# Order of two tables' row gathers in a mixture-of-experts stage: in turns, or four and four

## The chip, the cores and the metric

The kernel runs on one core of a Trainium2 chip. The metric is the device time of one execution in microseconds (us); the kernel before took 6220.4 us, the median of three executions (6211.05 to 6234.05).

## The reference, cut to what matters

Two layers of a hybrid trunk are computed for 128 prompt tokens and 512 sample tokens. Each layer is a token mixer (three recurrent branches, a merge, a residual) and then an expert layer, `_peer`, which the change touches. For each block of 128 tokens it does this:

```
qry = (xb @ wq).reshape(128, 8, 2, 64)             # 8 heads
s1, i1 / s2, i2 = top 16 of the scores of both halves
top_s, top_pos = top 16 of the 16 x 16 sums        # 16 experts per head and token
idx = i1 * 128 + i2 at top_pos
gate = softmax(top_s)
u = take(u_tab, idx);  act = gelu(dot of each u row with xb)
v = take(v_tab, idx);  out = sum over heads and experts of gate * act * v row
```

`u_tab` and `v_tab` have 16384 rows of 1024 float32 numbers per layer. With 8 heads and 16 experts a block needs 128 rows of each table for every token. There are five blocks: one of the prompt (block 0) and four of the sample (blocks 1 to 4).

## The kernel before, in words

Tokens lie on the 128 partitions. One **gather** is one indirect DMA that GpSimd (POOL) issues (`gather`, L2686): for each of the 128 tokens of a block it fetches one row of 4 KB, in all 512 KB, into one of 24 slots of on-chip memory (`ring`, each 128 x 1024). The row numbers are read from the on-chip tile `peer_idxs`. A block needs 128 gathers of u and 128 of v.

A u row is used by VectorE (DVE): `dot` (L2148) multiplies it with the block's 128 x 1024 activations and sums, one instruction of 128 x 1024. A v row is added up either by TensorE (PE), in `add_pe_row` (L1402, four matmul instructions per row, with a diagonal matrix of coefficients that ScalarE (ACT) makes at L1802), or by DVE, in `add_dve_row` (L2124). DVE adds four of the 16 rows of a head in block 1 (numbers 1, 5, 9 and 13, `DVE_ROWS`); all other sample rows are PE's.

The gathers of the four sample blocks form one list, `STREAM` (L614 to 622), and POOL issues it in that order. It runs over 33 **periods** n = 0 to 32. In period n the 16 u rows of head n (of the 32 heads of four blocks) come, and, in turns with them, the 16 v rows of head n - 1: u0 v0 u1 v1, and so on. Period 0 has u rows alone, period 32 v rows alone. A slot is chosen for each place of the list when the program is built: the slot taken longest ago among those that are open in that period (`OPEN`). 14 slots are open in periods 0 to 5, 10 in periods 6 to 8, 12 in 9 and 10, 14 in 11 to 15, and 22 from 16 on. Which slot a place gets hangs on the place and the period, not on the table. Before a gather POOL waits until the row that lay in the slot before was used (`need_slot`): for a u row until its dot is done, for a v row until PE or DVE has added it. POOL takes the list strictly in order, so one late slot holds up every later gather.

DVE works through the dots in order too (`head_of_dots`, L2583): dot i of head n, then, where they fall due, pieces of the softmax, after dot 2 the coefficients of head n - 1 (`head_coefs`, which wait for ACT's gelu), after dots 3, 7, 11 and 15 one DVE row of head n - 1 (in block 1), and then two steps of the routing (top-k and index work) of head n + 2. In periods 0 to 6 the last merge of the mixer (group B) goes on beside the stream, on PE, ACT, DVE and, at fixed places (`MERGED_AT`), POOL. In periods 7 to 10 DVE and PE also do residual and layer norm of that group (`aside` on DVE, `mix_product` on PE), and SyncE loads the weights for it. In periods 17 and 25 DVE finishes a block.

Ahead of the stream, block 0's gathers run beside the mixer; they do not come from `STREAM`. Block 0's v rows are added by DVE (`add_row`, L2167), one instruction of 128 x 1024 each.

Of the kernel before, what the change touches and what calls it, by code (L numbers as in the profile page):

```python
# [38 lines left out]
TOPK = 16  # L39
# [116 lines left out]
def trunk_program(nc, A, plan, debug=None):  # L156
    ctx = ExitStack()
    with ctx:
# [455 lines left out]
        PERIODS = [(e, r) for e in range(1, NB) for r in range(R_HEADS)]  # L614
        STREAM = []
        for n in range(len(PERIODS) + 1):
            for i in range(TOPK):
                if n < len(PERIODS):
                    STREAM.append((n, PERIODS[n][0], 0, PERIODS[n][1] * TOPK + i))
                if n:  # L620
                    STREAM.append((n, PERIODS[n - 1][0], 1, PERIODS[n - 1][1] * TOPK + i))
        TURN_DOTS = (0, 0, 8, 12)
        LEAD = (4, 5)
        FIRST_DOTS = LEAD[0] + sum(TURN_DOTS)
# [2222 lines left out]
```

How the kernel before makes its waits and increments, by code:

```python
    def join(self, eng):  # L149
        for m in self.marks:
            if m.known:
                eng.wait_ge(m.sem, m.base + len(m.known))
# [219 lines left out]
        def layer_over(eng, who):  # L373
            eng.wait_ge(next_layer[who], 1)
            eng.sem_clear(next_layer[who])
# [20 lines left out]
        def slab_free(eng, name):  # L396
            if name[0] == "row":
                eng.wait_ge(row_product, name[1] + 1)
            else:
                marks, milestone = released[name]
                eng.wait_ge(marks.sem, marks.value(milestone))
# [20 lines left out]
        def need_slab(eng, l, name):  # L422
            eng.wait_ge(slab_loaded[slab_of[l, name][4]], 16 * slab_count[l, name])
# [246 lines left out]
        def slot_free(eng, row):  # L670
            e, table, j = row
            if table == 0:
                eng.wait_ge(dot_done, e * SLOTS + j + 1)
            else:
                eng.wait_ge(rows_added if on_pe(e, j) else axpy_done, added(e, j))
# [10 lines left out]
        def need_row(eng, l, e, table, j):  # L687
            s = slot_of[e, table, j]
            eng.wait_ge(gathered[s], l * (16 * filled[s]) + 16 * times_in[e, table, j])
# [36 lines left out]
            def store_row(l, i):  # L727
                layer, j = CHUNKS[l][i]
                sp.wait_ge(row_summed, i + 1)
                sp.dma_start(mod_dram[layer, :, j * 512:j * 512 + 512], chunk_row(l, i)).then_inc(rows_stored, 16)
# [27 lines left out]
            def store_resid_block(b):  # L759
                sp.wait_ge(resid["B"].dve.sem, resid["B"].dve.value(("xb", b)))
                sp.dma_start(x_dram[b], XR["B"][:, b, :]).then_inc(xb_stored[b], 16)
```

## Time and profile before

| | |
|---|---|
| median of three executions | 6220.4 us (6211.05 to 6234.05) |
| profiled execution, its own time | 6217.64 us |
| its span, first to last instruction | 6215.8 us |
| busy: PE / DVE / ACT / POOL | 4986.7 / 4012.9 / 1524.0 / 3063.8 us |
| gathers in the whole program (L2686) | 2560, of which 2048 from `STREAM` |
| `STREAM` of the first layer, first issue | 1730.5 us |
| `STREAM` of the second layer, first issue | 4744.7 us |

The span is cut into stages by what POOL does. In each layer the stream begins at the times of the last two lines and ends with the layer. Within a stream, the periods are found by counting gathers: 16 in period 0, 32 in each of periods 1 to 31. A row of the timeline gives the start of an instruction, its duration, the engine, the line, the operation, and in brackets the idle time of the engine before it with what ended it. "issue" there is idle time that no wait explains.

### The profile page before, as it was taken

Reading aid. Unit: us, or ns where it says so; the run is one execution under the profiler, and the core shown is the slowest. Engines: PE = TensorE matmul, PEld = TensorE weight load, DVE = VectorE, ACT = ScalarE, POOL = GpSimd, SP = SyncE. Lnnn points to the kernel's source line nnn. Section 1 sums busy time; section 2 is a strip of 40 time slices with the busy share of each in tenths; the row PEclk is TensorE's granted clock in tenths of the full one; section 3 lists DMA queues with packets and bytes.
Section 4 is the critical chain, followed back from the end, with each engine's and each line's share of the span. In section 5 each row is a group of like instructions: output and inputs, shape, how many; then the busy total and the mean of one; then the engine's idle time right before and its main releaser. Section 6 shows DMA issues by size and latency. Waiting matters only on the chain. (4 is left out here: it accounts for less than half of the span.)

```text
span 6215.8 us, 58182 instructions
## 1 busy us (share of the span) xinstructions
PE 4986.7 (80%) x19711; PEld 3032.5 (49%) x19711; DVE 4012.9 (65%) x8527; ACT 1524.0 (25%) x3062; POOL 3063.8 (49%) x2860
## 2 busy tenths in 40 slices
PE   5888898988778787777767788989786877877776
PEld 3665874446555343233347758644665433423332
DVE  3236767666777776777633367677878777676763
ACT  4324321421111121211134343214201112221211
POOL 0010034425577677777720101344475776777775
PEclk8999999999889899999989999999898989999988
DMA  4363046538899999999962520465498999999997
GB/s 165 136 221 129 15 144 227 198 109 335 313 383 403 386 376 379 403 416 406 413 252 102 199 96 22 162 213 183 159 364 323 407 390 367 394 404 416 405 411 316
DMA packets 559876, 1731.15 MB, mean 279 GB/s; under 512 B 49114, under 2 KB 61552, under 8 KB 559400
## 3 DMA queue, kind: packets, MB, share of 16 engines
q0 software_dynamic: 368640, 1342.34, 55.5%
q1 hardware_dynamic: 190942, 385.09, 17.0%
q8 instruction: 160, 2.62, 0.2%
q14 instruction: 134, 1.10, 0.0%
HBM read 1713.52 MB, written 16.35 MB: 278 GB/s over the span
## 5 line engine op out<-in xcount | busy, mean ns | idle before, releaser
L1402 PE MATMUL ps<-arena 128*128 128x512 f32 x2152 | 1070.3, 641 | 288.4 <-DMA arena<-in_peer_v,peer_idxs 149.8
L2148 DVE CUSTOM_DVE_ANT_0 arena<-arena 128x1024 f32<-128x1024 f32 x794 | 970.0, 1225 | 500.5 <-DMA arena<-in_peer_u,peer_idxs 498.5
L2686 POOL DMA_INDIRECT arena<-in_peer_u,peer_idxs x794 | 863.6, 1088 | 554.4 <-DVE arena L2148 288.5
L2686 POOL DMA_INDIRECT arena<-in_peer_v,peer_idxs x710 | 774.9, 1091 | 414.0 <-issue 178.2
L1402 PEld LDWEIGHTS ps<-arena 128*128 128x128 f32 x2152 | 420.5, 204 | 905.5 <-issue 755.3
L954 PE MATMUL ps<-hT,slab 128*128 128x512 f32 (+1 forms) x2048 | 587.2, 448 | 24.7 <-DVE arena L2441 12.0
L1802 ACT ACTIVATE arena<-consts,arena 128x128 f32<-128x128 f32 x960 | 330.3, 393 | 874.6 <-PE ps L1402 503.0
L2148 DVE CUSTOM_DVE_ANT_0 states<-states,arena 128x1024 f32<-128x1024 f32 x294 | 359.6, 1224 | 233.0 <-DMA states<-in_peer_u,peer_idxs 231.1
L1313 PE MATMUL ps<-hT,slab 128*128 128x256 f32 (+1 forms) x2304 | 455.6, 352 | 44.2 <-ACT arena L1751 23.0
L1402 PE MATMUL ps<-slab,arena 128*128 128x512 f32 x776 | 379.8, 632 | 104.4 <-ACT arena L1802 61.1
L954 PEld LDWEIGHTS ps<-hT,slab 128*128 128x128 f32 x2048 | 328.2, 202 | 276.3 <-issue 256.7
L1313 PEld LDWEIGHTS ps<-hT,slab 128*128 128x128 f32 x2304 | 392.5, 196 | 102.1 <-ACT arena L1751 23.8
L2712 POOL TENSOR_TENSOR arena<-arena,consts 128x512 f32<-128x512 f32 x20 | 26.7, 1346 | 803.7 <-DVE arena L2309 803.5
L2686 POOL DMA_INDIRECT states<-in_peer_u,peer_idxs x294 | 323.3, 1100 | 147.9 <-issue 83.6
L2753 POOL TENSOR_TENSOR slab<-slab,arena 128x256 f32<-128x256 f32 x140 | 152.5, 1115 | 447.5 <-ACT slab L1727 447.5
L2686 POOL DMA_INDIRECT states<-in_peer_v,peer_idxs x252 | 299.0, 1186 | 120.7 <-issue 56.4
L1402 PE MATMUL ps<-mod_row,arena 128*128 128x512 f32 x456 | 246.1, 666 | 111.6 <-ACT arena L1802 59.9
L2148 DVE CUSTOM_DVE_ANT_0 slab<-slab,arena 128x1024 f32<-128x1024 f32 x190 | 232.6, 1224 | 154.4 <-DMA slab<-in_peer_u,peer_idxs 153.9
L1402 PE MATMUL ps<-states,arena 128*128 128x512 f32 x456 | 243.8, 663 | 103.1 <-DMA states<-in_peer_v,peer_idxs 50.1
L1402 PEld LDWEIGHTS ps<-slab,arena 128*128 128x128 f32 x776 | 149.0, 201 | 331.5 <-issue 276.2
L974 PE MATMUL ps<-hT,slab 128*128 128x128 f32 (+1 forms) x768 | 220.8, 449 | 36.0 <-issue 23.6
L1321 PE MATMUL ps<-arena 128*128 128x256 f32 (+1 forms) x1152 | 235.2, 348 | 9.1 <-DVE arena L2547 4.8
(315 smaller groups left out, 8337.4 us busy)
## 6 DMA issues: line engine op xcount, KB each, us to landing
slab<-in_w_in SPq DMA_DIRECT2D x88, 2048.0 KB, 9.9
slab<-in_ada_w SPq DMA_DIRECT2D x23, 2048.0 KB, 8.0
arena<-in_w_branch SPq DMA_DIRECT2D x36, 1024.0 KB, 22.8
slab<-in_w_out SPq DMA_DIRECT2D x12, 2048.0 KB, 16.4
slab<-in_peer_wq SPq DMA_DIRECT2D x12, 2048.0 KB, 18.1
arena<-mod_scratch SPq DMA_DIRECT2D x30, 512.0 KB, 11.4
arena<-in_peer_u,peer_idxs POOLq DMA_INDIRECT x794, 6.8
arena<-in_peer_v,peer_idxs POOLq DMA_INDIRECT x710, 7.7
```

The source lines that it names most:

```text
L954: last = mm(bank(i0 + c, s), wt[:, k, c * P:(c + 1) * P], hT[:, k, 0:tn], start=(k == 0), stop=(k == KC - 1))
L974: last = mm(bank(h, s), wt[:, k, h * P:(h + 1) * P], hT[:, k, 0:tn], start=(k == 0), stop=(k == KC - 1))
L1313: last = mm(ps[i % 2][:, 0:tn], slab_at(l, ("merge", g, m, hf))[:, k, c * P:(c + 1) * P], hT[:, k, t0:t0 + tn], start=(k == 0), stop=(k == ...
L1321: last = mm(ps[2 + i % 2][:, 0:tn], slab_at(l, ("branch", g, m, hf))[:, k, c * P:(c + 1) * P], BT[g][:, m * H + k, :], start=(k == 0), sto ...
L1402: last = mm(ps[ACC_BANKS[e][half]][:, :], diag[(added(e, j) - 1) % DIAGS], row(e, 1, j)[:, 512 * half:512 * half + 512], start=(j == PE_RO ...
L1802: fn(diag[(added(e, j) - 1) % DIAGS], C["ident"], ACT.Copy, scale=PK["coef"][:, j:j + 1]).then_inc(diag_ready, 1)
L2148: v.tensor_tensor_reduce(out=row(e, 0, j), in0=row(e, 0, j), in1=h_block(e), scale=1.0, scalar=0.0, op0=ALU.mult, op1=ALU.add, accum_out=p ...
L2686: g_.indirect_dma_start(out=row(e, table, j), out_offset=None, in_=(u_rows, v_rows)[table], in_offset=bass.IndirectOffsetOnAxis(ap=PKU["id ...
L2712: dn.pool.mark(g_.tensor_tensor(U["GRm"], U["GRm"], bc_mid(C[f"neg{d}"], H), ALU.add), ("GRm", d, n))
L2753: hg.pool.mark(g_.tensor_tensor(x, x, halves4(HG["k"][:, H * d:H * d + H, block_cols(n, d, s)], lv, d), ALU.mult), ("XK", lv, d, n))
```

## The change

The inner loop that builds `STREAM` steps over groups of four rows instead of single rows. The order within a period becomes u0 u1 u2 u3 v0 v1 v2 v3 u4 u5 u6 u7 v4, and so on. Periods 0 and 32 stay as they are. Which slot belongs to which place of the list stays as it is too; which row lies in it, and so what POOL waits for there, is different. The programs of DVE, PE and ACT are not changed, nor is SyncE's, but for the numbers that they wait for.

```diff
         for n in range(len(PERIODS) + 1):
-            for i in range(TOPK):
+            for four in range(0, TOPK, 4):
                 if n < len(PERIODS):
-                    STREAM.append((n, PERIODS[n][0], 0, PERIODS[n][1] * TOPK + i))
+                    STREAM += [(n, PERIODS[n][0], 0, PERIODS[n][1] * TOPK + i) for i in range(four, four + 4)]
                 if n:
-                    STREAM.append((n, PERIODS[n - 1][0], 1, PERIODS[n - 1][1] * TOPK + i))
+                    STREAM += [(n, PERIODS[n - 1][0], 1, PERIODS[n - 1][1] * TOPK + i) for i in range(four, four + 4)]
```

## Rows read from the trace of the kernel before

**Rows 1.** Windows, stream of layer one: us, engines' busy us (instructions), PE clock, DMA, GB/s.
```profile
1730.00:2484.00 754.00, 594.06 (x1585) 310.03 (x1584) 537.50 (x1291) 137.12 (x317) 562.81 (x513) 0.90 0.99 387
2484.00:3160.00 676.00, 517.30 (x1069) 206.71 (x1070) 453.68 (x1135) 131.33 (x322) 516.42 (x524) 0.92 1.02 410
```

**Rows 2.** Windows, periods 18 to 24; then L2686's idle time there (us, times).
```profile
2570.00:2854.00 284.00, 221.01 (x456) 89.11 (x456) 197.46 (x517) 54.00 (x134) 215.97 (x224) 0.92 1.03 415
...
  issue: 65.3, 214
  PE ps L1402: 3.0, 10
```

**Rows 3.** Timeline of POOL and DVE, period 14 of layer two.
```profile
5417.23 0.93 POOL L2686 DMA_INDIRECT arena<-in_peer_v,peer_idxs  x1 [0.30 <-issue]
5418.47 0.94 POOL L2686 DMA_INDIRECT arena<-in_peer_u,peer_idxs  x1 [0.30 <-issue]
...
5417.32 1.23 DVE L2148 CUSTOM_DVE_ANT_0 arena<-arena 128x1024 f32<-128x1024 f32 x1 [1.21 <-DMA arena<-in_peer_u,peer_idxs]
```

**Rows 4.** Timeline of POOL and DVE, period 14 of layer one.
```profile
2401.54 1.81 POOL L2686 DMA_INDIRECT arena<-in_peer_v,peer_idxs  x1 [0.30 <-issue]
...
2401.32 1.22 DVE L2148 CUSTOM_DVE_ANT_0 states<-states,arena 128x1024 f32<-128x1024 f32 x1 [2.04 <-DMA states<-in_peer_u,peer_idxs]
```

**Rows 5.** Timeline of POOL and DVE, block 0's v rows.
```profile
1554.76 1.70 POOL L2686 DMA_INDIRECT arena<-in_peer_v,peer_idxs  x1 [0.30 <-issue]
1556.76 1.71 POOL L2686 DMA_INDIRECT arena<-in_peer_v,peer_idxs  x1 [0.30 <-issue]
...
1554.36 1.28 DVE L2167 SCALAR_TENSOR_TENSOR arena<-arena 128x1024 f32<-128x1024 f32 x1 [0.71 <-DMA arena<-in_peer_v,peer_idxs]
1556.38 1.28 DVE L2167 SCALAR_TENSOR_TENSOR arena<-states,arena 128x1024 f32<-128x1024 f32 x1 [0.74 <-DMA states<-in_peer_v,peer_idxs]
```

**Rows 6.** Windows of layer one: periods 19, 17 and 13.
```profile
2610.80:2651.50 40.70, 30.71 (x63) 11.86 (x61) 27.85 (x70) 5.88 (x17) 30.94 (x33) 0.92 1.03 414
2524.60:2570.00 45.40, 31.08 (x64) 12.22 (x64) 34.54 (x85) 10.22 (x22) 35.65 (x32) 0.92 0.98 375
2355.00:2400.00 45.00, 32.38 (x67) 12.86 (x65) 28.36 (x73) 7.76 (x19) 35.54 (x32) 0.89 0.98 364
```

**Rows 7.** L2686's idle time in periods 6 to 12: layer one, then layer two.
```profile
  DVE arena L2124: 21.0, 7
  PE ps L1402: 18.7, 15
...
  DVE arena L2124: 22.9, 7
  PE ps L1402: 19.1, 13
```

**Rows 8.** Windows of layer one: periods 6 to 12 together, then 7 and 8.
```profile
1997.00:2355.00 358.00, 282.55 (x695) 137.19 (x695) 249.75 (x589) 67.47 (x155) 254.83 (x229) 0.89 0.98 376
2046.60:2104.60 58.00, 34.73 (x60) 13.64 (x61) 37.60 (x85) 8.61 (x18) 37.80 (x33) 0.79 1.03 418
2104.60:2160.00 55.40, 46.89 (x98) 19.31 (x97) 44.19 (x97) 9.80 (x20) 34.45 (x32) 0.91 0.94 354
```

**Rows 9.** Timeline of PE: rows after idle time of several lengths, and period 32.
```profile
2090.89 3.42 PE L1402 MATMUL ps<-arena 128*128 128x512 f32 x4 [3.05 <-DMA arena<-in_peer_v,peer_idxs]
...
2106.77 1.96 PE L1402 MATMUL ps<-arena 128*128 128x512 f32 x4 [0.21 <-DMA arena<-in_peer_v,peer_idxs]
...
3148.03 1.96 PE L1402 MATMUL ps<-slab,arena 128*128 128x512 f32 x4 [0.60 <-DMA slab<-in_peer_v,peer_idxs]
...
3163.32 17.33 PE L1402 MATMUL ps<-arena 128*128 128x512 f32 x40
```

## The prediction

> **What bounds the kernel now.** I read the windows by stage first, then POOL's idle time, then single gathers beside DVE's instructions. The stream takes 754 us for its first 496 gathers (periods 0 to 15), 1.52 us each, and 676 us for the last 528 (periods 16 to 32), 1.28 us each [rows 1]. In periods 18 to 24, 224 gathers take 284 us, and POOL's idle time there, 65.3 us in 214 pieces and 3.0 us in 10, is 0.30 us ahead of each gather and nothing else [rows 2]. So no slot is late there and POOL's own pace is the bound: a gather takes 0.94 us [rows 3], with 0.30 us that is 1.24 us, and 224 x 1.24 = 277.8 us, which leaves 6.2 us, or 0.9 us a period, that gathers take longer than that.
>
> A gather's duration hangs on DVE. In one place of period 14 a gather starts at 5417.23, a dot starts 0.09 us later, and both run at their usual length; the next gather starts 0.08 us before that dot ends and takes 0.94 us too [rows 3]. In layer one's period 14 a gather starts at 2401.54, 0.22 us after a dot that ends at 2402.54, and takes 1.81 us: 1.00 us to the dot's end and 0.81 us more [rows 4]. Ahead of the stream it stands twice with another DVE instruction of two 128 x 1024 inputs: 0.88 us to its end and 0.82 us; 0.90 us and 0.81 us [rows 5]. So a gather that starts while such an instruction runs takes the rest of that instruction and then 0.81 us. With u and v in turns one dot falls on two gathers, and in the steady periods it begins just after a gather has started, so it costs hardly anything. Where DVE has other large work, the two fall out of step: period 17, in which a block is finished, takes 45.4 us and POOL is busy for 35.65 us in it, against 40.7 us and 30.94 us in period 19 [rows 6].
>
> In sentences of its own, the rule that bears on it: the Trainium skill, "SBUF — State Buffer", section "Who interferes with whom", says that a DVE instruction with two inputs in SBUF contends with a GpSimd instruction that reads SBUF and not with one that only writes it, and adds that a tensor_tensor did not stall a DMA in its probe. By the addition gathers would never wait for dots, and the first rival below would be the whole result. The 1.81 us [rows 4] speak against it here; a gather reads its row numbers from SBUF, and so the first half of the rule fits.
>
> In periods 6 to 12 slots do hold POOL up. In layer one it waits 21.0 us in 7 pieces for DVE's added rows and 18.7 us in 15 for PE's; less 0.30 us a piece that is 18.9 and 14.2 us. In layer two it is 20.8 and 15.2 us [rows 7]. DMA moves 376 GB/s there against 418 in period 7, so the 358 us could shrink to 322 us before DMA is full [rows 8].
>
> **The change part by part.** No instruction is added or removed on any engine, and every gather stays. Three things follow from the order.
>
> First, POOL against DVE in periods 13 to 31. Four u rows now land one behind the other, at most 1.24 us apart, while DVE needs 27.85 / 16 = 1.74 us per dot with the routing between [rows 6]; so the dots run in groups of four, paced by DVE and no longer by landings, and then none come until the next four. I walk one group from the best start. Dots start at 0, 1.74, 3.48 and 5.22 us and take 1.23. Gathers start at -0.10 and 1.14, neither delayed. The third starts at 2.38, in the second dot, which ends at 2.97: it takes 0.59 + 0.81 = 1.40. The fourth starts at 4.08, and the third dot ends at 4.71: 0.63 + 0.81 = 1.44. The fifth starts at 5.82, and the fourth dot ends at 6.45: 1.44. The sixth to eighth start at 7.56, 8.80 and 10.04, undelayed, and the next group's first at 11.28. Eight gathers take 11.38 us in place of 8 x 1.24 = 9.92, 1.46 us more; four groups make 5.8 us a period, less the 0.9 us that are lost today, 4.9 us. Of the 38 such periods of both layers, 17 and 25 already run out of step (period 17 stands for both), and so does period 13 of layer one, at 45.0 us [rows 6]: 33 are left, 33 x 4.9 = 162 us. The bounds: nothing, if the two stay in step; 12.3 us a period, if each of 16 dots meets a gather as in [rows 5] (1.71 - 0.94 = 0.77), or 33 x (12.3 - 0.9) = 376 us. I take the walk, as the slow period 17 stands 4.7 us above period 19 by the same mechanism.
>
> Second, the slots in periods 6 to 12. DVE's row v1 waits in its slot until dot 3 is done. In turns v1 comes at place 3 and u3 at place 6 of eight; in fours u3 comes at place 3 and v1 at place 5, so the dot is done when the row lands, and the waits for DVE's rows go: 18.9 and 20.8 us. A head's first v row waits for the coefficients, made after dot 2: in turns v0 is at place 1 and u2 at 4, in fours at 4 and 2; about half of PE's 14.2 and 15.2 us goes. Together some 26 us a layer. What is late next is the shared DMA (36 us of room), and POOL, which meets the same groups of dots here: today's gathers and merges take 254.83 / 229 = 1.11 us [rows 8], so much is lost already, and I add 1.5 us for each of 7 periods. That leaves 15 us a layer, 30 in all. The bounds are 0 and 69 us, all of [rows 7].
>
> The price on DVE: after dot 3 it now waits for v1, two places after u3. Behind it stand two routing steps and dot 4. In period 7 places are 58.00 / 32 = 1.8 us apart [rows 8]; v1 lands 3.6 us after u3, dot 3 covers 1.2 of that, and u4 lands 5.4 us after v1, time for the 1.3 us of the row and the routing. So it costs nothing, except in period 8, where DVE is busy for 44.19 of 55.40 us; but there rows have landed before DVE comes to them. In periods 1 to 5 POOL hardly waits for slots, and its instructions average 562.81 / 513 = 1.10 us over the first half [rows 1], as long as the walk would make them (0.94 + 1.46 / 8 = 1.12): no change.
>
> Third, PE. Its four rows of a group come together and then it idles for some us, and after 3.05 us of idle time a row took 3.42 us in place of 1.96 [rows 9]. In the stream the slots hide it: with 22 slots a row has 22 x 1.27 = 28 us from its issue. At the end nothing does: in period 32 PE's rows run back to back, 17.33 us for ten [rows 9]. In turns its row before them took 1.96 us at a 2.5 us spacing; in fours it ends the last group one to three us later, and so does the layer: 2 us a layer, 4 in all (0 to 9).
>
> Sum: 162 - 30 + 4 = +136 us on the profiled execution's own 6217.6 (its span and 1.8 us around it), 6354 us. The median of the runs shown is 2.8 us above that execution, so the same holds for it within their scatter; I say 6354.
>
> **The rivals.** (1) Faster: POOL and DVE stay in step. The place is the waits on L2124 and on first v rows in periods 6 to 12; the price is their 26 us a layer with no added delay, less the tail: 6217.6 - 52 + 4 = 6170. For it: the step found itself in nearly every late period of both layers. Against: it needs a dot every second gather, and the routing between dots is uneven. It decides while the mean gather of periods 13 to 31 stays below 0.964 + 48 / (33 x 32) = 1.01 us. (2) Half of it: two delays in a group become one, 81 - 30 + 4 = +55, 6273. At a fifth of the cost, 32 us, all cancels: 6224, no change. (3) More: the first dot of a group meets a gather as well, at a random moment, so each of 16 dots costs 1.23 / 2 + 0.81 - 0.94 = 0.49 us, 7.8 a period: 33 x 6.9 = 228, and with the other terms 6420. (4) That the order does nothing: if DMA alone were the bound, POOL's pauses would vanish in its queue; 415 GB/s [rows 2] against 418 says that DMA is near full, but in period 17 DMA falls to 375 GB/s [rows 6] with POOL's delays, so they do not vanish.
>
> **How the numbers follow.** The forecast's own range, between rivals (2) and (3), is 6290 to 6400, with a chance of 0.50; (3) and above 0.10; (2) 0.10; cancelled within 0.5% (31 us, about what a measurement of this kernel can tell from no change) 0.10; (1) 0.20. So slower 0.70, same 0.10, faster 0.20. The range runs from 6170, the price of (1), to 6430, just above (3), which leaves out the worst of (3) and the best of (1).
>
> **What would show it.** Right: in periods 13 to 31 the mean gather is 1.10 to 1.16 us, periods take 45 to 46 us with idle time still 0.30 us a gather, and gathers of 1.3 to 1.6 us come in threes beside dots; the waits on L2124 are gone in periods 6 to 12, and those on PE halved. Wrong: late periods stay near 41 us (then rival 1), or POOL waits for dots or PE rows in them.

## The result, and the profile after

The kernel with the change takes 6435.73 us (median of 4 executions, 6429.45 to 6439.43) against 6215.73 us for the kernel before on the same chip (4 executions). The ratio is 1.0346 [1.0324, 1.0367]: slower by some 220 us, where the forecast was slower by 136. The profiled execution took 6439.43 us with a span of 6437.6 us, 221.8 us more than the span of before.

The top of the page after gives the engines' busy time, share of the span and number of instructions:

```profile
span 6437.6 us, 58182 instructions
...
PE 5074.7 (79%) x19711; PEld 3094.1 (48%) x19711; DVE 3970.4 (62%) x8527; ACT 1524.7 (24%) x3062; POOL 3309.8 (51%) x2860
```

POOL's busy time rose from 3063.8 to 3309.8 us, 246 us more for the same instructions; no other engine rose by as much as 90. So the gathers themselves became longer. The windows view, filtered to the gathers' line, tells where. Each row is one stage (periods 1 to 5, 6 to 12, 13 to 29, 30 and 31), first of layer one and then of layer two, and its columns are the window, its length, POOL's busy time in gathers and their number, PE's granted clock, the DMA share and GB/s. Before:

```profile
1759.00:1997.00 238.00, 177.06 (x161) 0.93 1.02 409
1997.00:2354.90 357.90, 251.24 (x225) 0.89 0.98 376
2354.90:3063.70 708.80, 542.91 (x544) 0.92 1.02 405
3063.70:3145.20 81.50, 61.97 (x65) 0.92 1.02 413
4771.70:5012.40 240.70, 180.30 (x160) 0.92 1.02 407
5012.40:5371.20 358.80, 246.01 (x225) 0.90 0.97 374
5371.20:6072.00 700.80, 534.87 (x545) 0.92 1.02 410
6072.00:6152.60 80.60, 61.08 (x65) 0.92 1.03 416
```

After:

```profile
1760.10:2016.00 255.90, 196.48 (x161) 0.91 0.98 379
2016.00:2376.90 360.90, 267.37 (x224) 0.89 0.97 373
2376.90:3170.30 793.40, 627.47 (x545) 0.87 0.97 363
3170.30:3251.60 81.30, 61.79 (x65) 0.92 1.02 408
4885.50:5138.20 252.70, 192.20 (x161) 0.91 1.00 385
5138.20:5494.30 356.10, 261.77 (x225) 0.91 0.98 378
5494.30:6293.50 799.20, 633.31 (x544) 0.87 0.97 360
6293.50:6374.30 80.80, 61.27 (x65) 0.96 1.02 409
```

Subtract row from row. For the mean gather, divide busy time by the gathers that a layer issues in these periods (160, 224, 544 and 64; a window's own count can take in a neighbour):

| periods | layer one, us | layer two, us | mean gather, layer one | both layers | forecast |
|---|---|---|---|---|---|
| 1 to 5 | +17.9 | +12.0 | 1.107 to 1.228 us | +29.9 | 0 |
| 6 to 12 | +3.0 | -2.7 | 1.122 to 1.194 us | +0.3 | -30 |
| 13 to 29 | +84.6 | +98.4 | 0.998 to 1.153 us | +183.0 | +162, with 30 and 31 |
| 30 and 31 | -0.2 | +0.2 | 0.968 to 0.965 us | 0.0 | in the row above |

From the first gather of period 32 to PE's last row, layer one went from 35.5 to 36.1 us and layer two from 36.1 to 36.2, +0.7 and +0.1 us (forecast +2 a layer). Some 8 us of the 221.8 lie outside these stages, 5 of them between layer one's last row and layer two's stream; their cause was not sought.

The late periods are where the time went, and there it is beside dots that gathers take longer: of the 238.1 us that the gathers of periods 13 to 29 take beyond 0.94 us each, those that start while a dot runs have 234.2. Period 20 of layer one, on the timeline of POOL and then of DVE; a row is the start, the duration, engine, line and operation, and in brackets the idle time before it:

```profile
2708.86 0.94 POOL L2686 DMA_INDIRECT slab<-in_peer_v,peer_idxs  x1 [0.31 <-issue]
2710.11 1.87 POOL L2686 DMA_INDIRECT slab<-in_peer_v,peer_idxs  x1 [0.30 <-issue]
2712.28 1.38 POOL L2686 DMA_INDIRECT slab<-in_peer_v,peer_idxs  x1 [0.30 <-issue]
2713.97 1.68 POOL L2686 DMA_INDIRECT slab<-in_peer_v,peer_idxs  x1 [0.30 <-issue]
2715.95 1.43 POOL L2686 DMA_INDIRECT slab<-in_peer_u,peer_idxs  x1 [0.30 <-issue]
...
2709.94 1.23 DVE L2148 CUSTOM_DVE_ANT_0 arena<-arena 128x1024 f32<-128x1024 f32 x1 [5.91 <-DMA arena<-in_peer_u,peer_idxs]
2711.63 1.23 DVE L2148 CUSTOM_DVE_ANT_0 arena<-arena 128x1024 f32<-128x1024 f32 x1
2713.63 1.21 DVE L2148 CUSTOM_DVE_ANT_0 arena<-arena 128x1024 f32<-128x1024 f32 x1
2715.38 1.21 DVE L2148 CUSTOM_DVE_ANT_0 arena<-arena 128x1024 f32<-128x1024 f32 x1
```

Four dots run 1.69 to 2.00 us apart with routing between them, and each catches a gather. The first dot starts at 2709.94 and ends at 2711.17; the gather of 2710.11 has 1.06 us of it left, and 1.06 + 0.81 is the 1.87 us that it takes. The next three come out in the same way (0.58, 0.87 and 0.64 us left; 1.39, 1.68 and 1.45 by the rule of [rows 4], 1.38, 1.68 and 1.43 measured). The group loses 0.93 + 0.44 + 0.74 + 0.49 = 2.60 us. The forecast's walk had lost 1.46.

That POOL waited for nothing else in late periods is seen in its idle time in periods 18 to 24 of layer one (us, times), the answer to [rows 2]; all of it is 0.30 us a gather:

```profile
  issue: 63.1, 207
  PE ps L1402: 5.2, 17
```

Periods 30 and 31 have the same order and lose nothing. There no routing is left, as no head n + 2 exists, and the dots follow each other directly. POOL and DVE in period 30 of layer one:

```profile
3179.93 0.98 POOL L2686 DMA_INDIRECT arena<-in_peer_v,peer_idxs  x1 [0.30 <-issue]
3181.20 0.99 POOL L2686 DMA_INDIRECT arena<-in_peer_u,peer_idxs  x1 [0.30 <-issue]
...
3178.87 1.23 DVE L2148 CUSTOM_DVE_ANT_0 states<-states,arena 128x1024 f32<-128x1024 f32 x1
3180.16 1.23 DVE L2148 CUSTOM_DVE_ANT_0 states<-states,arena 128x1024 f32<-128x1024 f32 x1
```

Dots 1.29 us apart and gathers 1.27 us apart go along together, each gather starting 0.17 to 0.19 us before a dot's end, which costs it 0.04 to 0.05 us.

### The profile page after: what moved, and what is told of

Its sections match the earlier page's. It is cut to its first block and busy times, and to the rows that moved or that the text cites. A ratio compares the mean times of both kernels' runs of the same rounds, so it can differ in the third digit from the quotient of the medians.

```text
span 6437.6 us, 58182 instructions
## 1 busy us (share of the span) xinstructions
PE 5074.7 (79%) x19711; PEld 3094.1 (48%) x19711; DVE 3970.4 (62%) x8527; ACT 1524.7 (24%) x3062; POOL 3309.8 (51%) x2860
## 5 line engine op out<-in xcount | busy, mean ns | idle before, releaser
L2686 POOL DMA_INDIRECT arena<-in_peer_u,peer_idxs x798 | 921.5, 1155 | 560.8 <-DVE arena L2148 291.2
L2686 POOL DMA_INDIRECT arena<-in_peer_v,peer_idxs x706 | 842.1, 1193 | 387.2 <-issue 184.1
L1402 PE MATMUL ps<-slab,arena 128*128 128x512 f32 x784 | 426.0, 703 | 169.7 <-DMA slab<-in_peer_v,peer_idxs 148.7
L1402 PE MATMUL ps<-states,arena 128*128 128x512 f32 x704 | 378.6, 683 | 182.1 <-DMA states<-in_peer_v,peer_idxs 162.8
L2686 POOL DMA_INDIRECT states<-in_peer_v,peer_idxs x314 | 387.4, 1234 | 130.8 <-issue 73.9
L2148 DVE CUSTOM_DVE_ANT_0 states<-states,arena 128x1024 f32<-128x1024 f32 x232 | 284.4, 1227 | 257.7 <-DMA states<-in_peer_u,peer_idxs 255.4
L1402 PEld LDWEIGHTS ps<-slab,arena 128*128 128x128 f32 x784 | 172.8, 226 | 418.9 <-issue 368.7
L2686 POOL DMA_INDIRECT states<-in_peer_u,peer_idxs x232 | 273.5, 1179 | 141.5 <-issue 60.2
L1402 PEld LDWEIGHTS ps<-states,arena 128*128 128x128 f32 x704 | 145.9, 215 | 385.2 <-issue 342.9
L2686 POOL DMA_INDIRECT slab<-in_peer_v,peer_idxs x196 | 233.6, 1192 | 59.8 <-issue 53.1
```

The costliest lines, as they stand in the source:

```text
L1402: last = mm(ps[ACC_BANKS[e][half]][:, :], diag[(added(e, j) - 1) % DIAGS], row(e, 1, j)[:, 512 * half:512 * half + 512], start=(j == PE_RO ...
L2148: v.tensor_tensor_reduce(out=row(e, 0, j), in0=row(e, 0, j), in1=h_block(e), scale=1.0, scalar=0.0, op0=ALU.mult, op1=ALU.add, accum_out=p ...
L2686: g_.indirect_dma_start(out=row(e, table, j), out_offset=None, in_=(u_rows, v_rows)[table], in_offset=bass.IndirectOffsetOnAxis(ap=PKU["id ...
```

## The experiments

The theory that the trace suggests, called the spacing in what follows (theory A of the expectations): what costs is not that u rows come in groups but that DVE puts routing between the dots of a group. Then dots come every 1.7 us or more while gathers come every 1.24, and a gather is held in nearly every dot. Its rivals: that grouping alone breaks the step; that the cost lies in the transfers or in the slots; that DVE's wait for the row v1 delays it. Times of one execution are called so; ratios are against the kernel before on the same chip.

**The routing moved behind the groups.** The change kept, and the eight routing steps of four dots issued in one lump after the fourth.

```diff
-                        for _ in range(2):
+                        for _ in range(8 if i % 4 == 3 else 0):
```

> The changed kernel (four and four), and on DVE the routing of head n + 2 is moved: eight routing steps after dots 3, 7, 11 and 15 in place of two after every dot. Gathers, their order and slots stay as changed. Theory A (a gather that starts while a DVE instruction with two large SBUF inputs runs is held to that instruction's end; with routing between the four dots, three of them meet a gather): the four dots now run 1.23 us apart, in step with gathers 1.24 us apart, so the mean gather of periods 13 to 31 falls from 1.17 us to 0.95 to 1.02, periods from 46 to 47 us to 40 to 42, and the time from 6436 to 6180 to 6290 us. Rival B (four rows of one table in sequence are served more slowly by DMA or HBM, whatever DVE does): no change, 6410 to 6450. Rival C (rows of a group wait longer for their user and slots come free late): DVE's routing comes later in a lump, so slots come free no earlier: no change or slower, 6430 or more.

Measured: 6215.06 us (10 executions), ratio 0.9998 [0.998, 1.0015]. The 220 us are gone with no gather moved back. Periods 13 to 29 of layer one take 705.1 us (before 708.8, after 793.4). The first three dots of a group in that kernel, POOL and then DVE:

```profile
2605.02 1.13 POOL L2686 DMA_INDIRECT arena<-in_peer_v,peer_idxs  x1 [0.30 <-issue]
2606.46 0.96 POOL L2686 DMA_INDIRECT arena<-in_peer_u,peer_idxs  x1 [0.30 <-issue]
2607.73 0.98 POOL L2686 DMA_INDIRECT arena<-in_peer_u,peer_idxs  x1 [0.30 <-issue]
...
2604.12 1.23 DVE L2148 CUSTOM_DVE_ANT_0 states<-states,arena 128x1024 f32<-128x1024 f32 x1 [4.36 <-DMA states<-in_peer_u,peer_idxs]
2605.39 1.22 DVE L2148 CUSTOM_DVE_ANT_0 states<-states,arena 128x1024 f32<-128x1024 f32 x1
2606.68 1.23 DVE L2148 CUSTOM_DVE_ANT_0 states<-states,arena 128x1024 f32<-128x1024 f32 x1
```

The first dot holds a gather for 0.19 us and thereby sets the gathers' phase: it pushes the next one to the end of the second dot. A gather that starts in the last 0.13 us of a dot loses nothing (0.13 + 0.81 = 0.94), and from there on the two, 1.27 to 1.29 us apart, move together. The group loses 0.19 + 0.02 + 0.04 us, and 0.04 more beside its fourth dot, in place of 2.60.

**The lump alone.** The kernel before, in turns, with the same edit of the routing as above.

> The kernel before (u and v in turns) with the same move of the routing on DVE, eight steps after every fourth dot. It is the control: if the routing lump alone were a gain, it would show here as well. Theory A: the dots after a lump come late and then run faster than their rows land, so they slide against the gathers: one or two of four meet one, mean gather 1.00 to 1.10 us in periods 13 to 31, time 6210 to 6340 us. Rivals B and C: as the kernel before, 6205 to 6235 (B), or slower by late slots, seen as POOL's idle time above 0.30 us a gather (C).

Measured: 6300.01 us (4 executions), ratio 1.0133 [1.0092, 1.0174]; the mean gather in periods 13 to 29 is 1.065 us in layer one. So the lump is not a gain by itself that covered the change's loss: in turns it costs. In periods 13 to 29 the dot after a lump starts 4.0 us after the one before it (2.6 in the kernel before) and the next follows after 1.9 us (2.6); the first three dots of a four then cost gathers 0.20 to 0.33 us each, against 0.11 to 0.12. Each of the two edits alone loses, and together they don't. Which kind of spacing suits depends on the order of the gathers.

**Short dots.** Two kernels, the change's order and turns, whose dots of the sample blocks run over 256 of 1024 columns; three quarters of these products are left out.

```diff
-                v.tensor_tensor_reduce(out=row(e, 0, j), in0=row(e, 0, j), in1=h_block(e), scale=1.0, scalar=0.0, op0=ALU.mult,
+                cols = slice(0, D if e == 0 else 256)
+                v.tensor_tensor_reduce(out=row(e, 0, j)[:, cols], in0=row(e, 0, j)[:, cols], in1=h_block(e)[:, cols], scale=1.0, scalar=0.0, op0=ALU.mult,
```

> The changed kernel with the dots of blocks 1 to 4 taken over 256 of the 1024 columns: three quarters of each of those products are left out, so its outputs are not the reference's and later routing picks other rows. Gathers, order and slots stay. A dot now takes about 0.35 us in place of 1.23. Theory A: few gathers meet a dot and then wait some 0.2 us: mean gather 0.94 to 0.98 us in periods 13 to 31, periods of 40 to 41 us, time 6150 to 6250 us. Rival B: the DMA pattern is the same, periods stay at 46 to 47 us and the time above 6400. Rival C: slots of u rows come free earlier, so only a part of POOL's slot waits in periods 7 to 9 goes, and the mean gather of the later periods stays at 1.17 us.

> The kernel before with the same short dots (three quarters of the products of blocks 1 to 4 left out). With the run above it shows what the order alone is worth when DVE hardly holds POOL. Theory A: mean gather 0.94 to 0.97 us throughout periods 13 to 31, within 20 us of the four-and-four kernel with short dots. Rival B: faster than that kernel by 150 to 200 us, as the full kernels are.

Measured: 6126.34 us in fours and 6142.92 in turns (one execution each). The fours came out below the 6150 to 6250 us expected, with the mean gather of 0.95 us that was expected. Without the holds the order costs nothing in periods 13 to 31 (765.1 and 763.8 us in fours, 766.9 and 766.8 in turns), so transfers and slots are not its price there. In periods 6 to 12 fours are better by 13.0 and 9.4 us (332.8 and 332.2 against 345.8 and 341.6). That is the second term of the forecast with next to no holds beside it: there in kind, but 11 us a layer and not 26.

**A sum with one input.** The change, with the dots of the sample blocks replaced by an instruction that sums the same 128 x 1024 row; the product with the activations is left out.

```diff
+                if e == 0:
...
+                else:
+                    v.tensor_reduce(pk(e)["dot"][:, j:j + 1], row(e, 0, j), AX.X, ALU.add).then_inc(dot_done, 1)
```

> The changed kernel, with the dot of blocks 1 to 4 replaced by a plain sum of the u row: one input of 128 x 1024 in place of two. The product with the activations is left out, so the outputs are not the reference's. DVE should be busy nearly as long per u row (1.0 to 1.2 us against 1.23), the routing stays between, and gathers, order and slots stay. Theory A (what holds a gather is a DVE instruction that reads two large inputs from SBUF): gathers that start in such a sum take 0.94 us as well, mean gather 0.94 to 0.99 us in periods 13 to 29, time 6120 to 6200 us. Rival F (any DVE instruction of that length holds a gather, or DVE's being busy delays POOL in another way): mean gather 1.12 to 1.18 us, time above 6380.

Measured: 6149.44 us (one execution). DVE is busy for as long, 1.20 to 1.22 us a sum, with the same routing between, and gathers start in the midst of the sums, but none is held: all 642 gathers that start in a sum, over 0.1 us after its start and over 0.25 us before its end, take less than 0.99 us. POOL and DVE (the lines have other numbers in this kernel):

```profile
2584.51 0.94 POOL L2689 DMA_INDIRECT arena<-in_peer_v,peer_idxs  x1 [0.30 <-issue]
2587.00 0.94 POOL L2689 DMA_INDIRECT slab<-in_peer_v,peer_idxs  x1 [0.30 <-issue]
...
2584.39 1.20 DVE L2152 TENSOR_REDUCE arena<-states 128x1 f32<-128x1024 f32 x1
2586.11 1.20 DVE L2152 TENSOR_REDUCE arena<-mod_row 128x1 f32<-128x1024 f32 x1
```

The gathers of 2584.51 and 2587.00 start with 1.08 and 0.31 us of a sum left; held as beside a dot, they would take 1.89 and 1.12 us. So it is not DVE's time that holds a gather. The sum lacks two things that the dot has, the second large input and the 128 x 1024 output, so this run alone does not tell which of them matters. Two other DVE instructions in the trace of the kernel after do. Both write 128 x 512 numbers to SBUF, the on-chip memory; L1974 takes one of its inputs from `ps`, the memory that PE writes its sums to, and L1977 takes both from SBUF. POOL and DVE, first beside L1974, then beside L1977:

```profile
5264.40 0.93 POOL L2686 DMA_INDIRECT states<-in_peer_u,peer_idxs  x1 [0.30 <-issue]
2146.64 1.15 POOL L2686 DMA_INDIRECT mod_row<-in_peer_u,peer_idxs  x1 [0.30 <-issue]
...
5264.27 0.69 DVE L1974 TENSOR_TENSOR arena<-ps,arena 128x512 f32<-128x512 f32 x1 [5.64 <-PE ps L1333]
2146.31 0.67 DVE L1977 SCALAR_TENSOR_TENSOR arena<-arena 128x512 f32<-128x512 f32 x1
```

Beside L1974 the gather has 0.56 us of the instruction left and takes its usual time; beside L1977 it has 0.34 us left and takes 0.34 + 0.81 = 1.15 us. In the traces of all runs, with the same limits as above, 104 of 104 gathers beside instructions of 128 x 512 with one input from `ps` go free, and 148 of 148 beside such with both from SBUF are held. So it is the second large input from SBUF and not the output. The Trainium skill, "SBUF — State Buffer", section "Who interferes with whom", has the same line between the two: a DVE instruction with at most one input in SBUF, outside its 2-port modes, does not contend with GpSimd, one with two contends with a GpSimd instruction that reads SBUF, and tensor_reduce never contends on this chip. The trace agrees: 0.94 us beside the sums, up to 1.87 beside the dots. One input is not always harmless, though: `tensor_scalar` over 128 x 1024 numbers of SBUF (L1942, 0.81 us) held a gather with 0.64 us left for 1.45 us in the kernel after, by the same rule, and such instructions held 45 of 48 over all runs.

**Groups of two.**

```diff
-            for four in range(0, TOPK, 4):
+            for four in range(0, TOPK, 2):
```

(with `range(four, four + 2)` in both lines under it)

> The list in twos: u0 u1 v0 v1 u2 u3 v2 v3 and so on; DVE as in the kernel before. Theory A, by the walk: of two dots 1.74 us apart the second is met by a gather, 0.46 us, eight times a period, 3.7 us a period above a floor of 40 us: mean gather 1.04 to 1.08 us in periods 13 to 29, about half of what the fours lose there, time 6290 to 6360 us. Rival D (any order but strict turns loses the step by chance and dots then meet gathers at random): as the fours, mean gather 1.15 to 1.18, 6400 to 6450 us. In both, periods 30 and 31, where no routing stands between the dots, run at 1.25 to 1.30 us a gather.

Measured: 6454.4 us (one execution). My expectation of 6290 to 6360 us, with a mean gather of 1.04 to 1.08, missed: groups of two cost as much as groups of four, with a mean of 1.188 and 1.181 us in periods 13 to 29. I had taken the first dot of a group as not met, so that two would lose a good deal less than four. Both dots of a pair are met. POOL and DVE:

```profile
2758.26 1.31 POOL L2686 DMA_INDIRECT arena<-in_peer_u,peer_idxs  x1 [0.31 <-issue]
2759.88 1.44 POOL L2686 DMA_INDIRECT arena<-in_peer_v,peer_idxs  x1 [0.30 <-issue]
...
2757.54 1.22 DVE L2148 CUSTOM_DVE_ANT_0 states<-states,arena 128x1024 f32<-128x1024 f32 x1 [2.00 <-DMA states<-in_peer_u,peer_idxs]
2759.30 1.21 DVE L2148 CUSTOM_DVE_ANT_0 mod_row<-mod_row,arena 128x1024 f32<-128x1024 f32 x1
```

Of the 544 dots of periods 13 to 29 in both layers, 466 cost a gather more than 0.05 us. With gathers starting every 1.24 us and a dot that takes 1.23, a gather starts in nearly every dot, wherever the dot begins; only a dot that begins just after a gather lets the next one start in its last 0.13 us.

A second expectation missed as well. In periods 30 and 31, where no routing stands between dots, I expected 1.25 to 1.30 us a gather in either theory; layer two has 1.29, but layer one took 93.4 us, 1.46 a gather. In its period 30 the two dots of a pair start 2.0 to 2.2 us apart, and the second waits 0.65 to 0.93 us for its row. The gathers of a pair's two u rows, held by the dots then running, start 1.96 us apart (3179.54 and 3181.50), and their rows' dots 1.99 us apart (3185.67 and 3187.66). So a step once lost can stay lost without routing: the held gathers space the next dots.

The time by itself fitted the rival too, by which any grouping breaks the step. The next run decides.

**Groups of two, routing behind the pairs.** The kernel above with four routing steps after the second dot of each pair.

```diff
-                        for _ in range(2):
+                        for _ in range(4 if i % 2 else 0):
```

> Twos, with four routing steps after the second dot of each pair in place of two after each. Theory A in the form that the run in twos left it (a held gather shifts the gathers and so the landings behind it, so one meeting inside a group takes the whole step away; without routing inside the group there is none): the two dots run 1.23 us apart, the step is found again, mean gather 0.97 to 1.03 us in periods 13 to 29, time 6195 to 6260 us against 6454 for twos. Rival D (an order that is not strict turns loses the step whatever DVE does between dots): 6400 us or more.

Measured: 6209.27 us (one execution), 245 us below the groups of two with routing between. Grouping alone does not break the step; the rival has fallen, and the spacing holds for pairs as for fours. The gathers' windows for periods 13 to 29 of layer one, columns as above: pairs, then pairs with the lump behind.

```profile
2367.60:3179.50 811.90, 646.11 (x544) 0.88 0.96 354
```

```profile
2352.40:3054.40 702.00, 536.13 (x544) 0.92 1.02 409
```

**Fours in the early periods alone.** The change for periods 0 to 12, turns after them, DVE as before.

```diff
+            many = 4 if n <= 12 else 1
-            for four in range(0, TOPK, 4):
+            for four in range(0, TOPK, many):
```

(with `range(four, four + many)`)

> Fours in periods 0 to 12 and turns from 13 on; DVE as in the kernel before. It shows alone what the order costs in the early periods, which the prediction put at 15 us a layer gained. By the stages of the changed kernel's trace: periods 1 to 5 some 15 us a layer slower, 6 to 12 even, 13 to 31 as before; time 6235 to 6265 us. If the early periods lose only because the late ones come later (no cause of their own): 6205 to 6225 us.

Measured: 6264.23 us (4 executions), ratio 1.0059 [1.0041, 1.0077], just within what was expected. The early periods by themselves lose some 30 us in the profiled execution: 255.1 and 255.6 us in periods 1 to 5, 32 us more than before, and 357.2 and 357.4 in 6 to 12, 2 us less. The rest was not expected: periods 13 to 31 of layer two took 808.6 us and those of layer one 784.4 (before: 781.4 and 790.3). Periods 30 and 31 of layer two alone, with no routing in them, took 89.2 us against 80.6. Why layer two's turns fell out of step more often there is open.

**DVE's row behind the lump.** The first kernel of this section, with the DVE row v1 added after the eight routing steps, so that its landing holds nothing up.

```diff
-                        if n and i % 4 == 3 and DVE_ROWS[PERIODS[n - 1][0]]:
-                            add_dve_row(l, PERIODS[n - 1][0], TOPK * PERIODS[n - 1][1] + DVE_ROWS[PERIODS[n - 1][0]][i // 4])
                         for _ in range(8 if i % 4 == 3 else 0):
                             next(route, None)
+                        if n and i % 4 == 3 and DVE_ROWS[PERIODS[n - 1][0]]:
+                            add_dve_row(l, PERIODS[n - 1][0], TOPK * PERIODS[n - 1][1] + DVE_ROWS[PERIODS[n - 1][0]][i // 4])
```

> Four and four with the routing in lumps of eight steps after every fourth dot, and DVE's own v row added after the lump in place of before it. Theory E (DVE, waiting after its fourth dot for a v row two places later, holds up its routing and dots in periods 1 to 8): periods 1 to 8 gain 3 to 8 us a layer against the lump alone, time 6195 to 6212 us. Against it (the wait is hidden by the time to the next u row): no change against the lump alone, 6205 to 6225 us, or a little slower, as the v row's slot comes free 2 us later.

Measured: 6207.72 us (7 executions), ratio 0.9977 [0.9962, 0.9991]. Periods 1 to 5 take 242.4 and 239.3 us against 245.8 and 241.5 without the move, 3.4 and 2.2 us less, and periods 6 to 12 are as they were (348.9 and 348.8). The time fits both sides of the expectation. The wait for v1 costs a few us a layer at most, and two profiles do not tell that apart: the next kernel, the same as this one up to period 12, takes 236.4 and 243.6 us in periods 1 to 5.

**The parts that pay.** Fours, lumps and the late DVE row up to period 12; turns and two routing steps a dot after it.

```diff
+            many = 4 if n <= 12 else 1
-                        for _ in range(2):
+                        for _ in range(2 if n > 12 else 8 if i % 4 == 3 else 0):
```

(and the DVE row behind the lump)

> Each order where it did best: fours, routing lumps and DVE's row after the lump in periods 0 to 12, turns and two routing steps a dot from 13 on. By the stages of the traces so far (6 to 12: 348 us with fours and lumps against 358 before; 13 to 31 in turns 781 to 790 us): 10 us a layer gained, time 6185 to 6210 us, just faster than both kernels. If the step of POOL and DVE in the late periods hangs on how the early ones end, periods 13 to 31 come out at 790 us or more and the gain is gone: 6210 to 6230 us.

Measured: 6201.14 us (5 executions), ratio 0.996 [0.9946, 0.9973]: 0.4% below the kernel before and 3.6% below the change, the lowest median of the kernels here that compute all of it. The gain stands in periods 6 to 12 (353.3 and 344.4 us, before 357.9 and 358.8); periods 13 to 31 took 780.5 us, as expected, and in layer two 795.1, above the 781 to 790 expected.

## Why the prediction was right or wrong

**What bounds late periods: right.** POOL's own pace did. Its idle time stayed at 0.30 us a gather, and the time came from the gathers' durations: 13 to 29 lost 183.0 us, and their gathers are as much longer (627.47 + 633.31 - 542.91 - 534.87 = 183.0).

**The rule for a held gather: right.** Rest of the dot plus 0.81 us gives four out of four gathers of period 20 within 0.02 us, and the 477 gathers of periods 13 to 29 that start beside a dot come within 0.01 us of it on average. Where DVE reads one of two inputs from `ps`, or sums a single one, gathers go free. The rule has an edge that the forecast did not need: of the gathers that start in the first 0.05 us of a dot, about half go free (206 of 407 with 0.3 us or more left, over all runs).

**The walk of a group: right in kind, and its term undersized.** The excess over 0.94 us a gather, summed over the 34 periods 13 to 29, went from 55.1 to 238.1 us, from 1.6 to 7.0 a period. The walk had 0.9 and 5.8. What failed is the choice of the best start, "dots start at 0" with a gather at -0.10, by which the first dot of a group meets none and the other three one each, 0.46 to 0.50 us. In the trace 444 gathers lose more than 0.05 us beside a dot, 13 for a period's 16 dots, 0.53 us each; 105 of the 136 first dots hold one. The dots were also not 1.74 us apart. That number was DVE's busy time by dot; the starts of the four are 1.7, 2.15 and 1.8 us apart in the mean. Rival (3), with 0.49 us for each of 16 dots, 7.8 a period, had the met first dot, but only a chance of 0.10.

**Which periods: wrong by two of nineteen.** I counted periods 30 and 31 among the slow ones. I had read 1.74 us a dot "with the routing between", and the code ends the routing two heads before the last; they lost nothing. That put 4 x 4.9 = 20 us too much into the sum. Leaving out 17, 25 and layer one's 13 as already out of step was right: these five became 4 us longer together. The other 29 lost 179 us, 6.2 each where the walk had 4.9, 37 us more. So 183 us measured against 162 is two misses that cancel in part.

**Periods 1 to 5, "no change": wrong, 29.9 us.** I argued that a mean of 1.10 us was as long as the walk would make it. That such periods already lost about the walk's price was so: their gathers took 56.6 us beyond 0.94 us each in the ten periods of both layers, 55.0 of it beside dots, 5.5 us a period where the walk has 5.8. What failed is again the walk's size, taken here as the most that can be lost. In fours the gathers take 87.9 us beyond 0.94: 77.2 beside dots (141 of 160 dots cost a gather more than 0.05 us, 117 before) and 10.3 beside DVE's added rows (1.6 before), a hold that the forecast had no term for. With the routing behind the groups the layers take 245.8 and 241.5 us there, so some 10 and 11 us of the loss is the spacing. Of the 7.8 us that layer one then still stands above the kernel before, moving the DVE row took 3.4, within what two profiles differ by; the rest is open.

**Periods 6 to 12: wrong, +0.3 us in place of -30.** The waits on L2124 did go. The answer to [rows 7], POOL's idle time in periods 6 to 12 of layer one and then of layer two:

```profile
  issue: 59.5, 197
  PE ps L1402: 17.7, 16
  DVE arena L2148: 11.9, 11
...
  issue: 59.5, 197
  PE ps L1402: 20.5, 20
  DVE arena L2148: 9.6, 8
```

Less 0.30 us a piece, the waits for PE are 12.9 and 14.5 us, hardly below the 14.2 and 15.2 of before: that half of them would go was wrong. New waits of 8.6 and 7.2 us stand for dots, all in periods 7 and 8, where ten slots are open; in the forecast only added rows could be late. The likely reason is that u rows of a group hold their slots until the spaced dots come to them: with the routing behind the groups these waits are 2.7 and 2.2 us. So the slots gave 11.6 and 14.3 us, not 26 a layer. The holds took them back: (1.194 - 1.122) x 224 = 16 us in layer one and as much in layer two, where I had put 10.5. A third of that, 10.5 us in both layers, is beside DVE's added rows, where the kernel before had none. The short dots put the gain without holds at some 11 us a layer, and the kernel with the routing behind the groups keeps 10 (348.0 and 348.9 us).

**DVE's wait for v1, at nothing, and the tail, at +4 us.** The first was off by 2 to 3 us a layer in periods 1 to 5 at most; the tail hardly came (+0.8 us in all).

**What was to show it.** The mean gather in 13 to 31 is 1.134 and 1.142 us, inside 1.10 to 1.16, and a period 46.0 and 46.3 us, at the upper edge of 45 to 46; but that mean takes in 30 and 31, and the others have 46.7 and 47.0. Idle time stayed at 0.30 us a gather and the waits on L2124 went, as said; those on PE were not halved. Held gathers come in threes and in fours: in periods 13 to 29, 58 groups have three dots that cost a gather, 57 have four and 21 fewer. Rival (1) fell, as the mean is far above 1.01; rival (2) too. The sum of the misses on the profiled execution: +21 us in late periods, +30 in periods 1 to 5, +30 in 6 to 12, -3 in the tails and some 8 elsewhere, 86 us. Together they carried the time past the upper end, which had room for rival (3)'s 7.8 us a late period but for no loss in the early ones.

## What to carry to other kernels

Where one engine's instruction delays another's, look at how the two sequences are spaced against each other: here 1.7 us or more against 1.24 cost 220 us, and 1.27 against 1.24 cost nothing, with the same instructions. A reordering of transfers changes the rhythm of their consumer as well, so walk both, from the worst start as well as the best, and where rows come in groups, move the consumer's small work to where the group ends (in turns the same move cost 1.3%). A stage that already pays a price is not safe from paying more of it: count in its rows how many instructions pay and how much, against the most that they could.

## What was unexpected of the hardware

Pace locks by itself in the good case. A held gather is released so that the next one starts near the end of the next dot, and with dots 1.27 to 1.29 us apart each later gather took 0.96 to 0.98 us; no wait in the program sets this. The hold goes one way: over all runs 6759 dots start while a gather of less than 1 us runs, and all but 13 of them take less than 1.4 us. The bad case can keep itself up too, as period 30 of the pairs shows. In the kernel before the lock was already costing something: with one-input sums periods 13 to 29 of layer one take 680.8 us at 417 GB/s where turns took 708.8, as the gathers' window of that run shows.

```profile
2329.30:3010.10 680.80, 514.80 (x545) 0.92 1.03 417
```

That is 0.946 us a gather, with 0.30 us between: the pace that POOL has when nothing holds it.
